# Five more projection units as a 512- and a 256-column stream into two banks

## What was changed

`WIDE_MIX` goes from 4 to 6 and `WIDE_IN2` from 3 to 6: units 4 and 5 of the first projection and 3, 4 and 5 of the second take the wide form, with a copy on ScalarE and a sum on VectorE for each. Unit 6 of both projections now waits for the sum of unit 4, and unit 7 for that of unit 5, by the line for wide units; two waits on scaled outputs in the first projection are gone. In the second, TensorE waits ahead of the second half of unit 6 (and of the attention position there) for the sum of unit 5. The special case of bank 2 for unit 3 is gone.

```diff
-WIDE_MIX, WIDE_IN2 = 4, 3
+WIDE_MIX, WIDE_IN2 = 6, 6
...
                     dve.wait_ge(unit_done, U_IN2 + m + 1)
-                    src = halves(wk[:, 2 if m == WIDE_IN2 else m % 2])
+                    src = halves(wk[:, m % 2])
...
                 if 2 <= m < WIDE_MIX + 2:
                     pe.wait_ge(wide_summed, m - 1)
-                elif m == 6:
-                    pe.wait_ge(proj_out, 5)
                 elif m == 8:
...
                     if m in (6, 7):
-                        if half:
-                            pe.wait_ge(proj_out, 6)
                         mm = tok_tile(u % SLOTS, half, wk[:, half], 4 * (m - 6))
...
-                bank = wk[:, 2 if m == WIDE_IN2 else m % 2]
+                bank = wk[:, m % 2]
                 for half in range(2):
                     k = position_time(m, half)
+                    if (m, half) == (M_ROWS, 1):
+                        pe.wait_ge(wide_summed, WIDE_MIX + WIDE_IN2)
                     if k is not None:
                         attend(k)
```

## What the kernel has to compute

```python
# first block
h = h + 0.5 * swiglu(rmsnorm(h, ffn1_norm), ffn1_w1, ffn1_w3, ffn1_w2)
proj = rmsnorm(h, mix_norm) @ w_in                     # 1024 -> 2560
u_pool, q, k, v, g = split(proj)                       # 512 each
h = h + concat(pool_mixer(u_pool), retention(q, k, v, g)) @ w_out
h = h + 0.5 * swiglu(rmsnorm(h, ffn2_norm), ffn2_w1, ffn2_w3, ffn2_w2)
x = rmsnorm(h, final_norm)
# second block
proj = rmsnorm(x, norm_mix) @ w_in_2
(qa, ka, va, qb, kc, vc, ksl, vsl, kw, vw, g_nsa, g_a, g_b) = split(proj)
y_a = sliding_window_attention(qa, ka, va)             # 8 heads of 64, window 128, sinks
y_b = nsa_attention(qb, compress(kc), compress(vc), ksl, vsl, kw, vw, sigmoid(g_nsa))
x = x + (sigmoid(g_a) * (y_a @ w_up_a) + sigmoid(g_b) * (y_b @ w_up_b)) @ w_out_2
x = x + (silu(g) * u) @ w_ffn_out                      # u, g: causal width-3 convolution of a projection
out = rmsnorm(x, norm_final)
```

## The kernel as it stood

| | us |
|---|---|
| median of 3 runs | 839.55 (839.41 to 840.27) |
| span of the profiled execution | 837.8 |
| TensorE busy in the span | 828.7 (99%) |
| VectorE busy | 639.9 (76%) |
| ScalarE busy | 447.6 (53%) |
| GpSimd busy | 88.1 (11%) |

### One profiled run, no edit

The page is one execution under the profiler, slowest core; times in us unless marked ns, Lnnn a source line. Parts: engine busy times, 40 slices in busy tenths (PEclk is TensorE's granted clock), DMA queues, the critical chain, the costliest instruction groups (busy, mean ns, idle before and its releaser), DMA issues.

```text
span 837.8 us, 13770 instructions
## 1 busy us (share of the span) xinstructions
PE 828.7 (99%) x5313; PEld 731.7 (87%) x5315; DVE 639.9 (76%) x791; ACT 447.6 (53%) x564; POOL 88.1 (11%) x93
## 2 busy tenths in 40 slices
PE   8999999999999999999999999999999999999996
PEld 6888888888988888888888899999998988888895
DVE  5786766667967587676667779897775898998897
ACT  6555444546324554544444756784425655665664
POOL 2000000004450300000000326000003000000001
PEclk9999999999999999999999999999999999999999
DMA  8876566564854467656656585567446455466541
GB/s 242 317 240 210 184 196 205 167 201 159 243 158 144 151 206 259 239 180 197 204 194 169 132 220 156 132 172 223 159 154 198 141 201 201 150 200 212 189 175 51
DMA packets 119970, 157.73 MB, mean 188 GB/s; under 512 B 4429, under 2 KB 104173, under 8 KB 119805
## 3 DMA queue, kind: packets, MB, share of 16 engines
q1 hardware_dynamic: 117292, 150.56, 56.9%
q0 software_dynamic: 1392, 5.34, 1.9%
q10 hardware_dynamic: 1248, 1.32, 0.5%
HBM read 154.42 MB, written 1.07 MB: 186 GB/s over the span
## 4 chain that ended last, share of the span: by engine, by line
PE 98%; DMA 1%; POOL 0%; ACTq 0%; DVE 0%; issue 0%; POOLq 0%; DVEq 0%
PE wk L1722 30%; PE acc L1844 20%; PE wk L1691 18%; PE wk L1730 16%; PE acc L1821 7%; PE wk L2171 1%; PE acc L2135 1%; PE acc L1738 1%; DMA x<-in_x 1%; PE acc L1691 1%; PE acc L2150 1%; PE wk L2233 1%; PE wk L2235 0%; PE acc L1857 0%; PE acc L2196 0%; PE wk L2031 0%
## 5 line engine op out<-in xcount | busy, mean ns | idle before, releaser
L1722 PE MATMUL wk<-xhl,w_hi 128*128 128x512 f32 x1104 | 268.9, 391 | 0.0
L1040 DVE TENSOR_TENSOR w_lo<-raw,w_hi 128x2048 fp32r<-128x2048 f32 x83 | 190.0, 2289 | 63.9 <-ACT w_hi L493 62.8
L1722 PEld LDWEIGHTS wk<-xhl,w_hi 128*128 128x128 f32 x1104 | 202.5, 188 | 38.9 <-issue 0.2
L493 ACT ACTIVATE w_hi<-raw 128x2048 fp32r<-128x2048 f32 x83 | 158.0, 1904 | 0.0
L1730 PEld LDWEIGHTS wk<-xhl,w_lo 128*128 128x128 f32 x1104 | 145.5, 191 | 8.0
L1730 PE MATMUL wk<-xhl,w_lo 128*128 128x256 f32 x1104 | 147.9, 282 | 0.0
L486 ACT ACTIVATE w_hi<-raw 128x2048 fp32r<-128x2048 f32 x55 | 104.6, 1910 | 51.6 <-PE wk L1691 29.9
L1023 DVE TENSOR_TENSOR w_lo<-raw,w_hi 128x2048 fp32r<-128x2048 f32 x48 | 110.2, 2300 | 21.3 <-ACT w_hi L486 21.1
L1844 PE MATMUL acc<-w_hi,hhl 128*128 128x512 f32 x480 | 119.4, 391 | 0.0
L1691 PE MATMUL wk<-xhl,w_hi 128*128 128x256 f32 x608 | 108.6, 286 | 0.0
L1844 PEld LDWEIGHTS acc<-w_hi,hhl 128*128 128x128 f32 x480 | 88.2, 188 | 17.1
(11 more groups left out here) (267 smaller groups left out, 965.6 us busy)
## 6 DMA issues: line engine op xcount, KB each, us to landing
raw<-in_ffn_w SPq DMA_DIRECT2D x65, 1024.0 KB, 5.4
raw<-in_w_in SPq DMA_DIRECT2D x24, 1024.0 KB, 6.8
raw<-in_w_ffn_in SPq DMA_DIRECT2D x22, 1024.0 KB, 5.1
raw<-in_w_ffn_out SPq DMA_DIRECT2D x11, 1024.0 KB, 4.9
raw<-in_w_out SPq DMA_DIRECT2D x8, 1024.0 KB, 4.9
arena<-bias_scratch POOLq DMA_DIRECT2D x4, 512.0 KB, 6.6
raw<-in_w_in SPq DMA_DIRECT2D x4, 512.0 KB, 7.1
raw<-in_cmp_w_k SPq DMA_DIRECT2D x2, 1024.0 KB, 5.5
```

The lines of the kernel that those rows point to most:

```text
L493: nc.scalar.activation(w_hi[:, s], raw[:, s], ACT.Copy).then_inc(hi_done, 1)
L1040: nc.vector.tensor_tensor(w_lo[:, s], raw[:, s], w_hi[:, s].bitcast(F32), ALU.subtract) \
L1722: mm = nc.tensor.matmul(bank, wh[:, c, cols], xhl[:, c].rearrange("p n t -> p (n t)"), start=c == 0, stop=False, skip_group_check=True)
```

## Measured

Run time went up by 0.85%.

| | before | after |
|---|---|---|
| median, us | 839.55 (839.41 to 840.27) | 847.0 (846.51 to 847.22) |
| span of the profiled execution | 837.8 | 845.2 |
| mean granted clock of TensorE | 0.999 | 0.993 |

The ratio is 1.0085 (95% interval 1.0073 to 1.0096): 7.45 us slower. The prediction was 846.0, with 843.5 to 848.4 as its range.

What follows compares the result with a forecast made beforehand. TensorE's streaming was taken to bound the kernel. In span, 837.8 - 0.2 (first projection) + 5.1 (second projection) + 1.6 (clock) = 844.3 us; as a median, 839.55 + 6.5 = 846.0 us, range 843.5 to 848.4.

Steps and rivals of the forecast that it cites:

- What bounds the kernel: Whole kernel: TensorE is 98% of the span, waiting for others only 2.5 us, all in the opening.
- The gain of a wide unit, 0.20 us: Each converted unit: TensorE streams take 5.56 us instead of 5.76, saving 0.20 us; five save 1.0.
- The rival by weight loads: Wide units: weight loads bound the unit, so fewer loads save 3.06 us per unit; 837.2 us in all, chance 0.02.
- First projection, -0.2: Units 4 and 5: 0.40 us saved, about 0.2 lost waiting at unit 6's retention scores; between -0.4 and 0.
- Second projection, +5.1: Middle of unit 6: TensorE idles 5.7 us for VectorE's unit 5 sum, starting 5.1 us later; bounds 4.5 to 5.7.
- The clock, +1.6: Behind unit 6's stall: TensorE's clock falls to 1.2 GHz, eight slow streams lose 1.6 us; ends 0 and 2.4.
- the 4.9 us behind the upper bound: Opening: at most 4.9 us went at half speed, 2.4 us lost, the upper end of the clock's cost.
- The rival without a fall of the clock, 844.4: Second projection, unit 6: the stall comes but the clock stays up; 844.4 us, chance 0.27.
- The carried 1.75 us between span and median: Whole kernel: the median of the runs, 839.55, is 1.75 us above the profiled span; this difference was carried over.

## Review

### Why the prediction came out as it did

- **What bounds the kernel**: held. Everything but the opening and the one stall is TensorE's own streaming, and a delay of 7.3 us in unit 6 is one of 7.36 at the end.
- **The gain of a wide unit, 0.20 us**: held, 5.56 us for a unit. The rival by weight loads falls: a unit with a third fewer loads takes 0.20 us less, and three such units without the stall give a ratio of 0.9998. The Trainium skill ("Perfetto Trace Analysis", section Identifying the Most-Contended Engine) reads TensorE's headroom from its MFU (its share of the peak rate) or from the busy share of its loads; the rival took the loads to be the limit, which asks for 3 us per unit here, and the measurement decides against it for these streams.
- **First projection, -0.2**: -0.13, with a wait of 0.18 at the scores where 0.2 was named. Held, also alone.
- **Second projection, +5.1**: 4.96. The place, the releaser and the time of VectorE's sum (513.96 for 514.00) came as forecast, but that it came within 0.04 us is luck, as two errors cancel inside: unit 4's scaling (line 1356) took 1.09 us to the next step instead of 0.61, so the slots start at 506.38 and not at 505.80; and the rounding error took 2.20 to the next step instead of 2.75. The prediction had kept 0.6 either way for that.
- **The clock, +1.6**: this is the term that was mis-sized. It measured 2.31 in the kernel after. The step that failed is the one that took eight low streams of the opening, 3.4 us, as the length of the low spell behind the stall. Those streams were called low by their spacing of 0.423 us alone; the profile gives the granted clock as 1.00 in that stretch (1 to 5 us), so no row of a low clock stood behind that length. TensorE worked 5.2 us at half clock, beyond even the 4.9 us behind the upper bound, while the loss stayed just within its 2.4. It isn't a fixed price either: the second projection alone paid 1.5. That it is a price of its own, and not another face of the stall, is shown by the run with the stall filled, 2.6 us faster. The rival without a fall of the clock, 844.4, is that kernel's time; to the tenth this is luck, as its executions lie 1.1 us apart.
- **Not in the sum**: 0.2 us in the opening, where the change has no part. The carried 1.75 us between span and median held (847.0 - 845.2 = 1.8).

The Trainium skill ("TensorE: Matmul & The Clock Gate", section HAM oscillation) describes idle gaps between bursts of matmuls that leave the next burst at the low clock. The two stalls of 5.45 us agree, with a granted clock of 0.50 behind them, and the filled one agrees from the other side, with 1.00. For stalls of 2.3 us the two profiled executions differ.

### What to carry to other kernels

When a step takes a buffer that a later consumer of a saturated engine also writes, that engine is tied to the place of the evacuating step in the other engine's program order; read that place, not the step's duration (here 0.69 us of work, 5.5 us of wait). A stall of TensorE of this length costs the clock as well, and harmless matmuls in the gap save that part while the order is being mended. And a form that is 0.20 us cheaper per unit has no room for even one such wait.

### What the runs showed of the hardware

The clock's fall has no fixed idle time in these runs. From the last matmul's end it came after 4.5 us in the tail of the kernel before, 3.9 in the kernel after, 2.0 in its second projection alone and 2.1 with the residual scaling later, while an idle time of 2.3 us passed without a fall in the profile of the scalings in unit 4. Of the ten executions of the two kernels with a stall of 2.3 us three had a mean clock of 0.996, lower than any of the kernel before on those chips (0.997 to 0.999), and these three were the slowest of the ten. One of the three was profiled, and shows the fall in the stall; for the other two that is likely but not shown, as the mean counts the idle end of the span too. The low spell of the kernel after and that of its second projection alone both lasted 6.8 us, but began 1.9 us apart against the stop (3.9 and 2.0 us behind it); the one that began later had more work in it and cost 0.8 us more. The one behind the 2.3 us stall lasted 3.4 us and cost 1.4.
